# Delta rule in a fused transformer block: the inverse of one token tile starts ahead of the other, and other work is moved around it

### What is the reference?

```
    kb = k * beta[..., None]
    lower = jnp.where(strict, jnp.einsum("bhncd,bhnkd->bhnck", kb, k) * decay, 0.0)
    tmat = lower + jnp.eye(c, dtype=f32)
    u = solve(tmat, v * beta[..., None])
    w = solve(tmat, kb * jnp.exp(g)[..., None])
    ...
    def step(state, inp):
        v_new = u_c - jnp.einsum("bhcd,bhde->bhce", w_c, state)
        o = (jnp.einsum("bhcd,bhde->bhce", qg_c, state)
             + jnp.einsum("bhck,bhke->bhce", intra_c, v_new))
        state = state * jnp.exp(gl_c)[..., None, None] + jnp.einsum("bhcd,bhce->bhde", kd_c, v_new)
        return state, o
...
    o_gdn = rms_norm(o_gdn, onorm_w) * jax.nn.silu(to_heads(gdn_z, GDN_HEADS).astype(f32))
```

### What does the change do?

The masks of level one are applied per tile, right behind that tile's preparation, and no longer behind the preparation of both tiles. The right-hand side (`v * beta`) is written to the buffer `LM_` and no longer to `T_`, on VectorE ahead of the last subtraction of its tile; TensorE waits for `inv_step0` ahead of its first product with it. The norm of group one leaves the inverse of group two: its squares and sums follow the scaling of k, its two multiplications per tile stand behind the copy of the output and behind the right-hand side of tile 1. `normed_from` gives the counts of the semaphore `gdn_out` in the new order.

```diff
--- before.py
+++ after.py
@@ -422,6 +422,10 @@
         def inner(n):
 
             return 10 * (n // 2) + 9 + n % 2
+
+        def normed_from(n, scale):
+
+            return (4, 7, 12, 17)[n] if scale else (0, 2, 10, 15)[n]
 
         def half_gap(hg, s):
 
@@ -761,8 +765,9 @@
                 U0, U1 = (lambda k: unit(0, k)), (lambda k: unit(1, k))
 
                 pe.wait_ge(S("r_done"), 6 * hg + 1)
+                pe.wait_ge(S("inv_step0"), 31 * hg + 31)
                 b = claim(side[0], "vn_done", 2 * hg + 1)
-                mm4(b, lambda k: U0(MT_)[:, k], lambda k: U0(T_)[:, k]).then_inc(S("vn_ready"), 1)
+                mm4(b, lambda k: U0(MT_)[:, k], lambda k: U0(LM_)[:, k]).then_inc(S("vn_ready"), 1)
                 beside()
                 pe.wait_ge(S("vn_done"), 2 * hg + 1)
                 pe.wait_ge(S("kd_done"), hg + 1)
@@ -781,7 +786,7 @@
                 beside()
                 pe.wait_ge(S("r_done"), 6 * hg + 6)
                 b = claim(side[0], "vn_done", 2 * hg + 2)
-                mm4(b, lambda k: U1(MT_)[:, k], lambda k: U1(T_)[:, k]).then_inc(S("vn_ready"), 1)
+                mm4(b, lambda k: U1(MT_)[:, k], lambda k: U1(LM_)[:, k]).then_inc(S("vn_ready"), 1)
                 beside()
                 pe.wait_ge(S("vn_done"), 2 * hg + 2)
                 b = claim(side[2], "o_raw", 2 * hg + 2)
@@ -1365,7 +1370,7 @@
 
             def o_root(hg, t):
 
-                act.wait_ge(S("gdn_out"), 5 * (2 * hg + t) + 2)
+                act.wait_ge(S("gdn_out"), normed_from(2 * hg + t, False) + 2)
                 c0 = slice(8 * t + 4 * hg, 8 * t + 4 * hg + 4)
                 run(g16(ORR)[:, c0], g16(OSS)[:, c0], ACT.Sqrt, "o_rms", scale=1.0 / HD, bias=EPS)
 
@@ -1400,11 +1405,12 @@
                     beside(half_gap(hg, n - 1) if n else 2)
                     act.wait_ge(S("t1_ready"), 12 * hg + n + 1)
                     run(unit(n % 2, T_), heads_of(side[n % 2]), ACT.Copy, f"T_done{n % 2}")
-                    if hg and n in (4, 8):
-                        o_root(0, n // 4 - 1)
                 beside(half_gap(hg, 11) + half_gap(hg, 12))
                 act.wait_ge(S("vn_ready"), 2 * hg + 1)
                 run(unit(0, LM_), heads_of(side[0]), ACT.Copy, "vn_done")
+                if hg:
+                    for t in range(TT):
+                        o_root(0, t)
                 beside()
                 act.wait_ge(S("s_ready"), hg + 1)
                 run(unit(0, KT), heads_of(side[1]), ACT.Copy, "s_done")
@@ -2057,14 +2063,14 @@
                 if not scale:
                     dve.wait_ge(S("o_raw"), n + 1)
                     tt(Q, O, O, mult, "gdn_out")
-                    dve.wait_ge(S("gdn_out"), 5 * n + 1)
+                    dve.wait_ge(S("gdn_out"), normed_from(n, False) + 1)
                     dve.tensor_reduce(g16(OSS)[:, c0], Q, AX_X, add).then_inc(S("gdn_out"), 1)
                     return
                 dve.wait_ge(S("o_rms"), n + 1)
                 dve.reciprocal(g16(ORR)[:, c0], g16(ORR)[:, c0]).then_inc(S("gdn_out"), 1)
-                dve.wait_ge(S("gdn_out"), 5 * n + 3)
+                dve.wait_ge(S("gdn_out"), normed_from(n, True) + 1)
                 tt(O, O, g16(ORR)[:, c0].unsqueeze(2).to_broadcast([P, 4, P]), mult, "gdn_out")
-                dve.wait_ge(S("gdn_out"), 5 * n + 4)
+                dve.wait_ge(S("gdn_out"), normed_from(n, True) + 2)
                 tt(O, O, heads4(onorm), mult, "gdn_out")
 
             for hg in range(2):
@@ -2100,6 +2106,22 @@
                     dve.wait_ge(S("kq_ready"), n + 1)
                     tt(unit(t, A_), four(side[2 * t][:]), unit(t, A_), mult, "L_done")
                 beside(2)
+
+                def masked(l, t):
+
+                    if l > 1:
+                        dve.wait_ge(S("t1_ready"), 12 * hg + 2 * (l - 2) + t + 1)
+                    else:
+                        dve.wait_ge(S(f"inv_step{t}"), 31 * hg + 4)
+                    tt(unit(t, LM_), unit(t, LT_), heads4(mask(3 + l)), mult, f"inv_step{t}")
+
+                def gated_values(t):
+
+                    dve.wait_ge(S("t1_ready"), 12 * hg + 11 + t)
+                    v = qkv[:, t, 2048 + CH * hg:2048 + CH * hg + CH]
+                    b = g16(BE)[:, 8 * t + 4 * hg:8 * t + 4 * hg + 4].unsqueeze(2).to_broadcast([P, 4, P])
+                    tt(unit(t, LM_), four(v), b, mult, "r_done")
+
                 for t in range(TT):
                     n = 2 * hg + t
                     inv = f"inv_step{t}"
@@ -2111,18 +2133,10 @@
                     stt(unit(t, LM_), unit(t, LT_), -1.0, heads4(mask(3)), mult, mult, inv)
                     dve.wait_ge(S(inv), 31 * hg + 3)
                     tt(unit(t, MT_), unit(t, LM_), heads4(ident), add, inv)
-
-                def masked(l, t):
-
-                    if l > 1:
-                        dve.wait_ge(S("t1_ready"), 12 * hg + 2 * (l - 2) + t + 1)
-                    else:
-                        dve.wait_ge(S(f"inv_step{t}"), 31 * hg + 4)
-                    tt(unit(t, LM_), unit(t, LT_), heads4(mask(3 + l)), mult, f"inv_step{t}")
-
-                for t in range(TT):
                     masked(1, t)
+
                 for n in range(12):
+
                     l, t = n // 2 + 1, n % 2
                     inv = f"inv_step{t}"
                     ready = 22 * hg + (2 * n if l < 6 else 20 + t)
@@ -2140,33 +2154,34 @@
                             x = unit(t, MT_)[o, :, o]
                             tt(x, x, four(side[2 + t][:])[o, :, o], sub, inv)
                     else:
+                        if t == 0:
+                            dve.wait_ge(S("qkv_done"), 12)
+                        gated_values(t)
                         dve.wait_ge(S("p_ready"), ready + 1)
                         tt(unit(t, MT_), unit(t, MT_), four(side[2 + t][:]), sub, inv)
-                    if hg and n in (3, 4, 7, 8):
-                        gdn_norm(0, (n - 3) // 4, n % 4 == 0)
                 beside(half_gap(hg, 11))
 
-                dve.wait_ge(S("qkv_done"), 12)
-                for t in range(TT):
-                    v = qkv[:, t, 2048 + CH * hg:2048 + CH * hg + CH]
-                    b = g16(BE)[:, 8 * t + 4 * hg:8 * t + 4 * hg + 4].unsqueeze(2).to_broadcast([P, 4, P])
-                    tt(unit(t, T_), four(v), b, mult, "r_done")
-                    if t == 0:
-                        k0 = four(qkv[:, 0, 1024 + CH * hg:1024 + CH * hg + CH])
-                        tt(k0, k0, g16(EKA)[:, 4 * hg:4 * hg + 4].unsqueeze(2).to_broadcast([P, 4, P]),
-                           mult, "kd_done")
+                k0 = four(qkv[:, 0, 1024 + CH * hg:1024 + CH * hg + CH])
+                tt(k0, k0, g16(EKA)[:, 4 * hg:4 * hg + 4].unsqueeze(2).to_broadcast([P, 4, P]), mult, "kd_done")
+                if hg:
+                    for t in range(TT):
+                        gdn_norm(0, t, False)
                 beside()
 
                 dve.wait_ge(S("o_ready"), 2 * hg + 1)
                 dve.tensor_copy(gdn_u(hg, 0), four(side[2][:])).then_inc(S("o_raw"), 1)
+                if hg:
+                    gdn_norm(0, 0, True)
                 beside()
 
                 dve.wait_ge(S("ks_ready"), hg + 1)
                 dve.wait_ge(S("r_done"), 6 * hg + 2)
                 for k in range(4):
                     c0 = 8 + 4 * hg + k
-                    R = unit(1, T_)[:, k]
+                    R = unit(1, LM_)[:, k]
                     stt(R, side[3][:, k * P:k * P + P], g16(NBEG)[:, c0:c0 + 1], R, mult, add, "r_done")
+                if hg:
+                    gdn_norm(0, 1, True)
                 beside(2)
                 dve.wait_ge(S("o_ready"), 2 * hg + 2)
                 dve.wait_ge(S("qs_done"), 4 * hg + 4)
```

### What does the profiler show before the change?

How to read it: one execution, slowest core, us unless ns; L and a number is a source line. 1 busy time by engine, 2 the same in 40 slices (tenths; PEclk the granted TensorE clock), 3 DMA queues, 4 the chain that set the end, 5 groups by cost and what they waited for, 6 DMA issues and landing times.

```text
span 2941.9 us, 37443 instructions
## 1 busy us (share of the span) xinstructions
PE 2872.8 (98%) x15082; PEld 2380.8 (81%) x15082; DVE 1658.0 (56%) x2078; ACT 1392.4 (47%) x1788; POOL 25.2 (1%) x43
## 2 busy tenths in 40 slices
PE   8999999999999999999999999999999999999998
PEld 6878777788888888878887878888888887888886
DVE  5786865544544444564445554444454567786555
ACT  5554455544444444454446454444444445455444
POOL 0000000000000000000000000000000000000000
PEclk9999999999999999999999999999999999999999
DMA  6543335555555555555552555555555654444553
GB/s 238 177 138 115 116 129 178 185 192 190 189 187 198 188 189 192 190 170 189 191 190 77 200 193 189 185 188 197 186 195 190 201 186 141 147 155 167 195 175 129
DMA packets 255846, 516.84 MB, mean 176 GB/s; under 512 B 8528, under 2 KB 8752, under 8 KB 254688
## 3 DMA queue, kind: packets, MB, share of 16 engines
q1 hardware_dynamic: 252896, 501.61, 51.3%
q0 software_dynamic: 2816, 13.33, 1.4%
HBM read 511.76 MB, written 2.10 MB: 175 GB/s over the span
## 4 chain that ended last, share of the span: by engine, by line
PE 94%; DVE 3%; ACT 2%; issue 1%; DMA 0%; SPq 0%; ACTq 0%; DVEq 0%
PE acc L488 86%; PE side L556 1%; PE side L693 1%; ACT ar L1162 1%; PE side L686 1%; DVE ar L1881 1%; PE side L821 1%; PE side L584 0%; DVE ar L1884 0%; DMA raw<-in_ev_w_in 0%; DVE wlo L1893 0%; PE side L965 0%; PE side L1005 0%; PE side L974 0%; ACT whi L1173 0%
## 5 line engine op out<-in xcount | busy, mean ns | idle before, releaser
L1893 DVE TENSOR_TENSOR wlo<-raw,whi 128x1024 fp32r<-128x1024 f32 x948 | 1154.8, 1224 | 1082.5 <-ACT whi L1173 1081.3
L1173 ACT ACTIVATE whi<-raw 128x1024 fp32r<-128x1024 f32 x948 | 998.8, 1060 | 1158.5 <-PE acc L488 1157.6
L488 PE MATMUL acc<-whi,xh 128*128 128x512 f32 x3008 | 825.2, 396 | 5.5 <-ACT whi L1173 5.3
L488 PE MATMUL acc<-wlo,xh 128*128 128x512 f32 x3008 | 805.8, 390 | 0.4 <-DVE wlo L1893 0.2
L488 PE MATMUL acc<-whi,xl 128*128 128x512 f32 x3008 | 805.5, 390 | 0.0
L488 PEld LDWEIGHTS acc<-wlo,xh 128*128 128x128 f32 x3008 | 564.5, 188 | 121.3 <-DVE wlo L1893 3.3
L488 PEld LDWEIGHTS acc<-whi,xl 128*128 128x128 f32 x3008 | 565.3, 188 | 119.8
L488 PEld LDWEIGHTS acc<-whi,xh 128*128 128x128 f32 x3008 | 556.0, 189 | 117.5 <-issue 6.8
L488 PE MATMUL acc<-whi,hTh 128*128 128x512 f32 x784 | 212.0, 392 | 0.0
L488 PE MATMUL acc<-wlo,hTh 128*128 128x512 f32 x784 | 209.7, 389 | 0.1
L488 PE MATMUL acc<-whi,hTl 128*128 128x512 f32 x784 | 209.6, 389 | 0.0
(11 more groups left out here) (269 smaller groups left out, 1269.2 us busy)
## 6 DMA issues: line engine op xcount, KB each, us to landing
raw<-in_ffn_w_gate SPq DMA_DIRECT2D x88, 1024.0 KB, 5.1
raw<-in_ffn_w_up SPq DMA_DIRECT2D x88, 1024.0 KB, 5.1
raw<-in_ffn_w_down SPq DMA_DIRECT2D x88, 1024.0 KB, 5.0
raw<-in_ev_w_in SPq DMA_DIRECT2D x56, 1024.0 KB, 5.1
raw<-in_od_w_in SPq DMA_DIRECT2D x48, 1024.0 KB, 5.1
raw<-in_w_in SPq DMA_DIRECT2D x32, 1024.0 KB, 5.3
raw<-in_ev_w_out SPq DMA_DIRECT2D x16, 1024.0 KB, 5.0
raw<-in_od_w_out SPq DMA_DIRECT2D x16, 1024.0 KB, 5.0
```

The lines of the kernel that those rows point to most:

```text
L488: mm = pe.matmul(acc[2 * pair + t][:], x[:, k0 + j, t * P:t * P + P], w[:, ring, j], start=start and j == 0, stop=stop and j == 1)
L1173: act.activation(whi[:, place % RING], raw_granule(place), ACT.Copy).then_inc(S("hi_done"), 1)
L1893: dve.tensor_tensor(wlo[:, place % RING], raw_granule(place), whi[:, place % RING].bitcast(F32), ALU.subtract).then_inc(S("lo_done"), 1)
```

### How fast was the old version?

| | before |
|---|---|
| time, median of 3 runs | 2944.04 us (2942.87 to 2949.03) |
| time of the profiled execution | 2943.67 us |
| its span | 2941.9 us |
| granted TensorE clock, mean | 0.994 |
| PE busy | 2872.8 us (98%) |
| VectorE (DVE) busy | 1658.0 us (56%) |
| ScalarE (ACT) busy | 1392.4 us (47%) |
| delta rule (the products of L686) | 187.3 to 379.8 us |
| PE busy in 200 to 220 us, granted clock | 17.89 of 20 us, 0.91 |
| PE busy in 260 to 280 us | 17.95 of 20 us |
| PE busy in 300 to 320 us | 17.86 of 20 us |
| PE busy in 340 to 360 and 360 to 380 us | 18.64 and 18.62 of 20 us |
| PE waits for ACT `whi` in 185 to 400 us | 2.6 us, once |
| VectorE idle ahead of three steps between 362 and 381 us | 3.96, 2.63 and 5.68 us |
| load of a ScalarE table ahead of group one's first root | 1.28 us |

### What happened to the run time?

Run time stayed within half a per cent, down by 0.38%.

| | before | after |
|---|---|---|
| time, median of 5 runs | 2945.25 us (2942.87 to 2949.58) | 2934.35 us (2933.67 to 2936.3) |
| ratio to before, 95% interval | | 0.9962, 0.995 to 0.9974 |
| span of the profiled execution | 2941.9 us | 2934.5 us |
| PE busy | 2872.8 us | 2874.2 us |
| first to last product on full blocks (L686, after L690) | 187.5 to 379.8: 192.3 us | 188.1 to 370.3: 182.2 us |

The kernel is 0.38% faster (0.26 to 0.5%), some 11 us. The profiled execution gained 10.1 us in the stretch of the delta rule, and gave 2.1 us back behind it: from the last product to the end it took 2941.9 - 379.8 = 2562.1 us before and 2934.5 - 370.3 = 2564.2 us after. Its first product on full blocks also came 0.6 us later (188.1 against 187.5), so its whole span is 7.4 us shorter and not 11; of the five executions after, the profiled one was the slowest (2936.3 us).

A forecast was written before the change was run, and what follows sets the result against it. TensorE was taken as the bound, its idle time nearly all waits for VectorE. 4.2 + 3.4 + 0.9 + 0.8 = 9.3 us, 2944.0 to 2934.7 us, 8 times in 10 between 2931 and 2939.5.

The forecast's parts named there:

- Start of the inverse: Where TensorE waits for the first mask in both groups: mask of tile 0 as fifth operation removes both waits, 4.2 us.
- Tile 1's mask: At the start of the inverse: due only after one more granule of 3 us.
- The five operations: VectorE's operations up to tile 0's mask in group two: 5 x 0.7 us from 303.8, mask there at about 307.3.
- Right-hand side early: End of the inverse, first product with the right-hand side: waits of 2.0 and 1.38 us both go, 3.4 us.
- Norms out of the inverse: Wait of 1.36 us before the products at 358.23: some 0.4 stays, 0.9 us gained; nothing counted for the norms' return.
- The clock: After group one's wait, four matmuls take 2.06 instead of 1.2 us at lowered clock; half of some 1.7 us counted, 0.8.
- The way to a slower kernel: Relocated norms (6.0 us) and table load (1.3 us) on the path, end-of-inverse gain lost to ScalarE waits: 2947 us; slower 0.03.

### Why was the prediction right, and where it wasn't?

The main cause: five waits of TensorE for VectorE, 9.0 us in the stretch of the delta rule, shrank to 0.6 us and 0.5 us without a releaser, and since TensorE, 98% busy, is the bound from there to the end, everything behind moved up. The time went from 2945.25 to 2934.35 us (ratio 0.9962, 0.995 to 0.9974); forecast was 2934.7 us.

- Start of the inverse: forecast was that the first mask, made as the fifth operation and not the ninth, is there before TensorE asks, and that 4.2 us go. It was there: TensorE's gap shrank by 2.18 us in each group, and with only the masks staggered the stretch was 4.4 us shorter and the kernel at 0.9985 (0.9976 to 0.9994). Tile 1's mask, no earlier than before, was hidden behind a granule.
- The five operations were reckoned at 0.7 us each. The Trainium skill, "VectorE: DVE Perf Modes", section on the TRN2 errata, gives (N + 151)/0.96 ns for a float32 addition of two tensors, 691 ns measured at N = 512. The trace agrees for the multiplications here: 0.69 us.
- Right-hand side early: forecast was that the waits of 2.0 and 1.38 us both go, 3.4 us. Here a term was mis-sized. In group one it went. In group two only 0.93 us did: VectorE splits a granule and then makes the right-hand side, 0.69 us, in front of the last subtraction of tile 0, which so begins 2.64 us (352.34 - 349.70) after the block of products begins and not 2.06 (360.29 - 358.23); 0.46 us stays. That makes 3.0 us and not 3.4. With this part alone the stretch was 3.4 us shorter, which includes a somewhat cheaper spell of low clock, and the kernel at 0.9996 (0.9987 to 1.0005), no measurable gain.
- Norms out of the inverse: forecast were 0.9 us at one wait, of which 0.4 us stays, and no cost at the new place. Measured were 0.76 us (1.36 to 0.60), a stretch shorter by 0.8 us with only the norms moved, and no new wait of TensorE behind the inverse, in that kernel or in the changed one.
- The clock: forecast was half of a loss of 1.7 us. This step was a guess between two cases, and one pair of profiles can't decide it. Inside the stretch all 1.8 us went. But between 185 and 400 us exactly one long wait was followed by a lowered clock in either kernel: before it was group one's first, after it was the wait for ScalarE behind the stretch, at a cost of 1.7 us. In the two profiled executions the clock's loss was moved and not saved. The place is not the change's doing alone: with only the norms moved, nothing ahead of group two differs from before, and yet the clock fell behind group one's second wait (2.05 us) and not behind its first (2.11 us). What the clock is worth in the median is read from the table below: some 2.3 us, so the 0.8 us of the forecast was probably too small.
- The way to a slower kernel, norms (6.0 us) and the root's table load (1.3 us) on the path: it didn't come. VectorE had waits of 4.0, 2.6 and 5.7 us there before, and TensorE had granules ready; after, VectorE still idled 4.15 us at the end of them.
- The Trainium skill, "ScalarE: Activation LUTs", section "What ACT_TABLE_LOAD costs", has 1283 ns for the load and a drain of 1380 ns with it. The trace agrees with the first, 1.28 us, and shows no drain: ScalarE's copy ahead of it ended at 354.90, the load ran from 354.92 to 356.20, the root started at 356.21.

The sum by rows: 2 x 2.18 + 2.05 + 0.93 + 0.76 = 8.1 us, and with 1.8 us of clock 9.9 of the 10.1 us by which the stretch shrank.

The mean granted clock of each execution, recorded in steps of 0.001, divides the gain in the time. Mean time in us of the executions at equal clock, with their number:

| clock | before | changed | only masks staggered | only right-hand sides early | only norms moved | changed, norms back in the inverse |
|---|---|---|---|---|---|---|
| 0.994 | 2942.95 (12) | 2934.38 (4) | 2938.93 (2) | none | none | 2935.12 (5) |
| 0.993 | 2945.51 (5) | 2936.30 (1) | 2940.94 (7) | 2943.15 (5) | 2945.17 (6) | 2936.83 (1) |

At 0.994 the changed kernel is 8.6 us faster, near the 8.1 us of waits. At 0.993 the masks are worth 4.6 us, the right-hand sides 2.4 and the norms 0.3: 7.3 us together. The other 2.3 of the 10.9 us go with the clock: four of the five executions of the changed kernel stood at 0.994, and 12 of 30 before. The medians of the parts alone gained 4.8, 1.4 and -0.2 us, 4.9 us less together than the whole, and the clock accounts for most of that, since at equal clock 1.3 us are left: with only the right-hand sides early or only the norms moved, none of 21 executions reached 0.994. From 0.994 to 0.991 one step of the clock is worth 1.5 to 2.6 us in the kernel before, and some of the groups are small, so these differences are good to a microsecond or two. Whether the change raised the mean clock, or five executions happened to stand high, no run here settles.

That the forecast time lies within 1 us of the measured one is partly luck: the forecast gain was 9.3 us and the measured one 10.9, in an interval of 7.7 to 14.7 us, and the median before, taken again beside the changed kernel, stood 1.2 us above the 2944.04 us that the forecast started from. The waits were forecast at 8.5 us, a little too much, and the clock at 0.8, probably too little.

### What carries over to other kernels?

Where two chains are worked off alternately by the same engines, look at what the first step of the first chain really needs, and issue just that first: work prepared for both chains in a block makes the bounding engine wait once per block, here 2.1 us each time. The same holds at the end: an operand that needs no result of the chain belongs into a hole of its engine ahead of the last link, though not directly in front of it if that engine is then late. When judging which move was worth it, count the waits of the bounding engine: relieving VectorE of 6 us of norms gave 0.8 us, reordering ten operations 4.4 (both read from the stretch). And compare executions at equal granted clock where you can: the 2.4 us of the right-hand sides could not be told from nothing in the medians here, and at equal clock all five executions lay below the five of the kernel before.

### What did the runs show of the hardware?

TensorE's granted clock fell behind waits of 2 us too, and not always behind the same ones: between 185 and 400 us the six kernels have fifteen waits of 2.0 us or more, and eight were followed by a spell of low clock. Where it fell: in the kernel before behind the wait of 2.11 us in group one (window 200 to 210: 0.83) and not behind 2.05 and 2.14; with only the masks staggered behind 2.05; with only the right-hand sides early behind 2.14 and not behind 2.11; with only the norms moved behind 2.05 and not behind 2.11 and 2.14; behind the stretch, at the wait of 2.6 us for ScalarE, in four of the six; in both kernels without a wait above 1.4 us in the stretch there was none in it. Those whose cost was worked out from rows took 1.5 to 1.8 us, a sweep of four matmuls taking up to 1.91 or 2.07 us in it and not 1.07 or 1.18. In a spell TensorE falls from its level of 2.4 to that of 1.2 GHz: in the kernel before, the granted clock of the window 207 to 209 us is 0.50, with TensorE busy throughout. The two levels are those of the Trainium skill, "TensorE: Matmul & The Clock Gate", Part 1, which also says that the phase of the clock's control varies from run to run; the traces agree in that the wait of 2.11 us was followed by a spell in the kernel before and not in the one with only the norms moved, though the two have the same work up to there. So one pair of profiles doesn't tell what clock a removed wait saves: a later wait can have the spell, and it can move with nothing changed ahead of it.
